# Two LoRA products as 64-row tiles in two PSUM banks, and the last output tile's second half in two pieces

## What was changed

Preparation: both products are issued at step 0, as products with 64 rows each, the decay into bank 6 from rows 0 to 63 and the rate into bank 7 from rows 64 to 127. The zero halves of the weights and their memsets go. As bank 7 also holds the recurrence, its product of slot 1 now waits until ScalarE has read the rate of the pair being prepared. Gate: the last tile has three pieces (512, 256 and 256 columns) for products, gate operations and squares; the last piece's product goes to bank 0.

```diff
+        PIECES = [(t, n, slice(n * 512, (n + 1) * 512)) for t in range(NT - 1) for n in range(2)]
+        PIECES += [(NT - 1, 0, slice(0, 512)), (NT - 1, 1, slice(512, 768)), (NT - 1, 1, slice(768, 1024))]
+        def pieces_of(t):
+            return [(x, n, cols) for x, (tile, n, cols) in enumerate(PIECES) if tile == t]
+        def gate_bank(x):
+            return (4, 5, 6, 7, 4, 5, 6, 7, 0)[x]
+        def sq_bias_count(x):
+            return sum(cols.stop < D for _, _, cols in PIECES[:x + 1])
...
 # GpSimd
-            pool.memset(lora_w[0][64:128, 0, :], 0.0).then_inc(zeros_ready, 1)
-            pool.memset(lora_w[0][0:64, 1, :], 0.0).then_inc(zeros_ready, 1)
...
-            pool.wait_ge(z_mm, NJ)
-            chain(pool.memset(lora_w[1][64:128, 0, :], 0.0))
-            pool.memset(lora_w[1][0:64, 1, :], 0.0).then_inc(zeros_ready, 1)
...
 # ScalarE, slot step 1
-                        act.activation(iclr, bank(6), ACT.Sigmoid, bias=a0).then_inc(aa_ready, 1)
+                        act.activation(iclr, bank(7), ACT.Sigmoid, bias=a0).then_inc(aa_ready, 1)
...
 # ScalarE, end
-                for n in range(2):
-                    half = slice(n * 512, (n + 1) * 512)
-                    act.wait_ge(gate_pre, 2 * t + n + 1)
+                for x, n, half in pieces_of(t):
+                    act.wait_ge(gate_pre, x + 1)
                     act.activation(gate[t % 2][:, half], gate[t % 2][:, half], ACT.Sigmoid).then_inc(gate_ready, 1)
                 table(SQRT)
...
+                for x, n, half in pieces_of(t):
+                    act.wait_ge(h_ready, 3 * NT + x + 1)
+                    act.activation(out_rows[t % 2][:, half], h_res[:, t, half], ACT.Square, accum_out=ss4[:, x:x + 1]).then_inc(sq_ready, 1)
...
 # VectorE, end
-                for n in range(2):
...
+                for x, n, half in pieces_of(t):
+                    dve.wait_ge(gate_mm, x + 1)
+                    dve.scalar_tensor_tensor(out=gate[t % 2][:, half], in0=bank(gate_bank(x))[:, 0:half.stop - half.start], scalar=rs3[:, t:t + 1], in1=gate_b[:, half], op0=ALU.mult, op1=ALU.add).then_inc(gate_pre, 1)
+                    dve.wait_ge(gate_ready, x + 1)
                     chain(dve.tensor_tensor(gate[t % 2][:, half], ple_proj[:, t, half], gate[t % 2][:, half], ALU.mult))
                     dve.tensor_tensor(h_res[:, t, half], h_res[:, t, half], gate[t % 2][:, half], ALU.add).then_inc(h_ready, 1)
+                for x, n, half in pieces_of(t)[:-1]:
+                    dve.wait_ge(sq_ready, x + 1)
...
 # TensorE, slot
                     if 1 <= k < 7:
+                        if k == 1:
+                            pe.wait_ge(aa_ready, min(q + 3, NP))
                         pe.wait_ge(s_ready, 7 * q + k)
                         pe.matmul(bank(7)[:, P * (k % 4):P * (k % 4) + P], step_mat[:, k, :], state[:, k, :], start=True, stop=True).then_inc(seq_mm, 1)
...
-                        pe.matmul(bank(6), lora_w[q > 0][:, 0, cols], z[:, 12, :], start=True, stop=True).then_inc(prep_mm, 1)
+                        for n, rows in enumerate((slice(0, 64), slice(64, 128))):
+                            pe.matmul(bank(6 + n), lora_w[q > 0][rows, n, cols], z[rows, 12, :], start=True, stop=True).then_inc(prep_mm, 1)
                     if step == 1:
                         pe.wait_ge(sg_ready, q + 1)
-                        pe.matmul(bank(6), lora_w[q > 0][:, 1, cols], z[:, 12, :], start=True, stop=True).then_inc(prep_mm, 1)
...
 # TensorE, end
-            def gate_product(t, n):
+            def gate_product(x):
+                t, n, cols = PIECES[x]
...
+                if x >= 4:
+                    pe.wait_ge(gate_pre, min(x - 3, 4))
```

More of the change, by code:

```diff
@@ L279, in hybrid_trunk @@
         ss3, rs3 = small[:, 152:156], small[:, 156:160]
-        ss4, rs4, sq_bias = small[:, 160:168], small[:, 168:172], small[:, 172:176]
+        ss4, rs4, sq_bias = small[:, 176:185], small[:, 168:172], small[:, 172:176]
         rms_eps = small[:, 26:27]
@@ L674, in copy @@
                 return pool.tensor_scalar(out, in_, 1.0, 1.0, ALU.mult, ALU.mult)
-            pool.memset(lora_w[0][64:128, 0, :], 0.0).then_inc(zeros_ready, 1)
-            pool.wait_ge(zeros_ready, 1)
-            pool.memset(lora_w[0][0:64, 1, :], 0.0).then_inc(zeros_ready, 1)
-            pool.wait_ge(zeros_ready, 2)
             for n, b in enumerate(shift_buf):
                 pool.memset(b[:, 0:1], 0.0).then_inc(zeros_ready, 1)
-                pool.wait_ge(zeros_ready, n + 3)
+                pool.wait_ge(zeros_ready, n + 1)
             def slot(k, prep):
@@ L706, in _ @@
                 mask(h)
-            pool.wait_ge(z_mm, NJ)
-            chain(pool.memset(lora_w[1][64:128, 0, :], 0.0))
-            pool.memset(lora_w[1][0:64, 1, :], 0.0).then_inc(zeros_ready, 1)
-            pool.wait_ge(zeros_ready, 5)
             for u in range(4 * NH):
@@ L1019, in _ @@
                     act.wait_ge(out_stored[t % 2], 32 * (t // 2))
-                for n in range(2):
[L1021 to L1026, removed]
+                for x, n, half in pieces_of(t):
+                    act.wait_ge(h_ready, 3 * NT + x + 1)
+                    act.activation(out_rows[t % 2][:, half], h_res[:, t, half], ACT.Square, accum_out=ss4[:, x:x + 1]).then_inc(sq_ready, 1)
+                act.wait_ge(sq_ready, x + 1)
+                act.wait_ge(sq_bias_ready, sq_bias_count(x - 1))
+                act.activation(rs4[:, t:t + 1], ss4[:, x:x + 1], ACT.Sqrt, scale=1.0 / D, bias=sq_bias[:, t:t + 1]).then_inc(root_ready, 1)
         @block.vector
@@ L1126, in _ @@
                                          in1=h_hi[:, k, :].bitcast(F32), op0=ALU.mult, op1=ALU.subtract).then_inc(hf_lo, 1)
-            dve.wait_ge(zeros_ready, 4)
+            dve.wait_ge(zeros_ready, 2)
             for j, (n, kind, what) in enumerate(jobs):
@@ L1398, in _ @@
                     dve.tensor_tensor(h_res[:, t, half], h_res[:, t, half], gate[t % 2][:, half], ALU.add).then_inc(h_ready, 1)
-                dve.wait_ge(sq_ready, 2 * t + 1)
-                dve.tensor_scalar(sq_bias[:, t:t + 1], ss4[:, 2 * t:2 * t + 1], 1.0 / D, RMS_EPS, ALU.mult, ALU.add).then_inc(sq_bias_ready, 1)
+                for x, n, half in pieces_of(t)[:-1]:
+                    dve.wait_ge(sq_ready, x + 1)
+                    if half.start == 0:
+                        dve.tensor_scalar(sq_bias[:, t:t + 1], ss4[:, x:x + 1], 1.0 / D, RMS_EPS, ALU.mult, ALU.add).then_inc(sq_bias_ready, 1)
+                        dve.wait_ge(sq_bias_ready, sq_bias_count(x))
+                    else:
+                        dve.scalar_tensor_tensor(out=sq_bias[:, t:t + 1], in0=ss4[:, x:x + 1], scalar=1.0 / D, in1=sq_bias[:, t:t + 1], op0=ALU.mult, op1=ALU.add).then_inc(sq_bias_ready, 1)
                 dve.wait_ge(root_ready, t + 4)
@@ L1440, in slot @@
                             pe.wait_ge(lora_in, 48)
-                            pe.wait_ge(zeros_ready, 2)
                         if q == 1:
                             pe.wait_ge(lora_in, 96)
-                            pe.wait_ge(zeros_ready, 5)
-                        pe.matmul(bank(6), lora_w[q > 0][:, 0, cols], z[:, 12, :], start=True, stop=True).then_inc(prep_mm, 1)
+                        for n, rows in enumerate((slice(0, 64), slice(64, 128))):
+                            pe.matmul(bank(6 + n), lora_w[q > 0][rows, n, cols], z[rows, 12, :], start=True, stop=True).then_inc(prep_mm, 1)
                     if step == 1:
                         pe.wait_ge(sg_ready, q + 1)
-                        pe.matmul(bank(6), lora_w[q > 0][:, 1, cols], z[:, 12, :], start=True, stop=True).then_inc(prep_mm, 1)
                     if step == 2:
@@ L1807, in gate_product @@
                     pe.wait_ge(ple_ready, KE + 2 * NT)
-                if t >= 2:
-                    pe.wait_ge(gate_pre, 2 * (t - 2) + n + 1)
+                if x >= 4:
+                    pe.wait_ge(gate_pre, min(x - 3, 4))
                 for k in range(KD):
-                    if t == 0 and n == 0:
+                    if x == 0:
                         pe.wait_ge(gw_lo_ready, k // 2 + 1)
                     half, row = divmod(k, KD // 2)
-                    hi, lo = (x[half][:, row, n * 512:(n + 1) * 512] for x in (gate_hi, gate_lo))
-                    for x, (rows, w) in enumerate(((n3_hi, hi), (n3_hi, lo), (n3_lo, hi))):
-                        ins = pe.matmul(bank(4 + 2 * (t % 2) + n), rows[:, t, k, :], w, start=(k == 0 and x == 0), stop=(k == KD - 1 and x == 2))
+                    hi, lo = (w[half][:, row, cols] for w in (gate_hi, gate_lo))
+                    for i, (rows, w) in enumerate(((n3_hi, hi), (n3_hi, lo), (n3_lo, hi))):
+                        ins = pe.matmul(bank(gate_bank(x))[:, 0:cols.stop - cols.start], rows[:, t, k, :], w, start=(k == 0 and i == 0), stop=(k == KD - 1 and i == 2))
                 ins.then_inc(gate_mm, 1)
@@ L1829, in _ @@
             ple(PLE_BEFORE[1])
-            gate_product(0, 0)
```

(7 more changed lines are left out.)

## The program it belongs to

```python
z = rms_norm(h) @ w_in                      # 512 x 3328, token-shifted in the RWKV columns
w_log = -softplus(-(w0 + tanh(w_lo) @ w2)) - 0.5     # w_lo: 512 x 64, w2: 64 x 512
decay = exp(-exp(w_log))
a = sigmoid(a0 + a_lo @ a2)                          # a_lo: 512 x 64, a2: 64 x 512
k = k * (1 + (a - 1) * k_a)
y = rwkv7_recurrence(r, decay, k, v, -kk, kk * a)    # 8 heads of 64, chunks of 64 tokens
...                                                  # attention, w_out, mixture of experts
gate = sigmoid(rms_norm(h) @ Wg + bg)                # 512 x 1024 @ 1024 x 1024
h = h + gate * (p @ Wp)
out = rms_norm(h)
```

## Baseline

| | |
|---|---|
| median of 3 runs | 837.08 us (836.54 to 837.36) |
| the profiled execution's own time | 835.57 us |
| its span | 833.8 us |
| TensorE matmul busy | 739.0 us (89%) |
| VectorE busy | 316.5 us (38%) |
| ScalarE busy | 284.0 us (34%) |
| chain that ended last | PE 61%, DMA 16%, DVE 8%, ACT 7% |

### Profiler output for the unedited kernel

The page is one execution under the profiler, slowest core; times in us unless marked ns, Lnnn a source line. Parts: engine busy times, 40 slices in busy tenths (PEclk is TensorE's granted clock), DMA queues, the critical chain, the costliest instruction groups (busy, mean ns, idle before and its releaser), DMA issues.

```text
span 833.8 us, 11348 instructions
## 1 busy us (share of the span) xinstructions
PE 739.0 (89%) x4690; PEld 525.3 (63%) x4690; DVE 316.5 (38%) x640; ACT 284.0 (34%) x505; POOL 71.8 (9%) x102
## 2 busy tenths in 40 slices
PE   2999999998898998999889998999987796967993
PEld 2877777965687887879744466555554353533783
DVE  3333342556455565673411172211211111124556
ACT  5422334147483755654402020110100000124364
POOL 0000010044010100000000001111111100000000
PEclk9999999999999999999989998999998988997997
DMA  8233241110000000002191792999999999986002
GB/s 284 99 101 101 75 129 53 50 53 25 1 1 2 1 2 1 1 5 98 64 392 56 315 377 87 411 420 418 421 420 421 419 420 422 415 362 253 1 26 75
DMA packets 41445, 151.61 MB, mean 182 GB/s; under 512 B 5936, under 2 KB 19888, under 8 KB 28336
## 3 DMA queue, kind: packets, MB, share of 16 engines
q1 hardware_dynamic: 36784, 142.39, 43.3%
q0 software_dynamic: 4608, 8.46, 2.7%
HBM read 146.67 MB, written 12.62 MB: 191 GB/s over the span
## 4 chain that ended last, share of the span: by engine, by line
PE 61%; DMA 16%; DVE 8%; ACT 7%; issue 4%; SPq 3%; DVEq 0%; POOL 0%; ACTq 0%; POOLq 0%
PE psum L1479 11%; DMA arena<-w_in 11%; PE psum L1736 8%; PE psum L1648 7%; PE psum L1592 4%; PE psum L1752 3%; DMA arena<-p_in 3%; PE psum L1475 3%; PE psum L1549 2%; PE psum L1816 2%; PE psum L1601 2%; PE psum L1801 2%; SPq L601 2%; PE psum L1678 2%; ACT L780 1%
## 5 line engine op out<-in xcount | busy, mean ns | idle before, releaser
L1736 PE MATMUL psum<-arena 128*64 128x256 f32 x1024 | 123.4, 403 | 23.1 <-DMA arena<-w_in 22.0
L1479 PE MATMUL psum<-parts 128*128 128x512 f32 x528 | 126.3, 399 | 3.5 <-DVE parts L1125 2.2
L1736 PEld LDWEIGHTS psum<-arena 128*64 128x64 f32 x1024 | 77.8, 146 | 73.6 <-DMA arena<-w_in 29.0
L1479 PEld LDWEIGHTS psum<-parts 128*128 128x128 f32 x528 | 99.8, 190 | 29.0 <-issue 8.4
L971 ACT ACTIVATE arena<-psum,arena 128x256 f32<-128x256 f32 x16 | 7.6, 473 | 170.4 <-PE psum L1736 170.4
L1752 PE MATMUL psum<-arena 128*64 128x512 f32 x256 | 58.5, 599 | 7.6 <-ACT arena L973 7.6
L1648 PE MATMUL psum<-arena 128*128 128x512 f32 x128 | 58.6, 611 | 4.8 <-DMA arena<-w_out_in 4.8
L1322 DVE SCALAR_TENSOR_TENSOR arena<-psum,arena 128x256 f32<-128x256 f32 x16 | 7.7, 484 | 142.1 <-ACT arena L971 142.1
L1198 DVE COPY_PREDICATED arena<-arena,psum 128x512 f32<-128x512 uint32 x40 | 29.3, 733 | 63.4 <-PE psum L1601 54.5
L1120 DVE TENSOR_TENSOR parts<-arena,parts 128x2048 fp32r<-128x2048 f32 x13 | 29.8, 2293 | 61.7 <-ACT parts L843 61.7
L1592 PE MATMUL psum<-arena 128*128 128x128 f32 x320 | 43.0, 278 | 6.0 <-ACT arena L906 3.1
(11 more groups left out here) (246 smaller groups left out, 1038.8 us busy)
## 6 DMA issues: line engine op xcount, KB each, us to landing
arena<-w_in SPq DMA_DIRECT2D x64, 1024.0 KB, 24.1
arena<-w2e_in SPq DMA_DIRECT2D x32, 1024.0 KB, 25.7
arena<-w_in_in SPq DMA_DIRECT2D x13, 1024.0 KB, 5.7
arena<-w_out_in SPq DMA_DIRECT2D x2, 2048.0 KB, 8.3
arena<-gate_w_in SPq DMA_DIRECT2D x4, 1024.0 KB, 21.8
arena<-y_rows SPq DMA_DIRECT2D x8, 512.0 KB, 6.7
arena<-x_in SPq DMA_DIRECT2D x4, 512.0 KB, 4.9
arena<-bias_in SPq DMA_DIRECT2D x8, 256.0 KB, 2.9
```

The source lines that it names most:

```text
L1479: ins = pe.matmul(zb, w[:, n % 2, k, c:c + P], h[:, k, :], start=first, stop=last)
L1736: ins = pe.matmul(bank(2 + s)[64 * e:64 * e + 64, m * DE:(m + 1) * DE], x_slot_t[s][:, k, 64 * e:64 * e + 64], sb[w][:, e, k, :], start=(k ...
```

## Measured

Change in run time: +0.38%.

The kernel takes 839.43 us (median of 9 runs, 838.05 to 841.23) against 837.08 us (9 runs, 834.0 to 839.19). The ratio is 1.0038 with a 95% interval of 1.0024 to 1.0052, that is 2.0 to 4.4 us slower, with 3.2 us in the middle of it; the two medians themselves lie 2.35 us apart. 837.9 us and "within 0.2%" were forecast, with a range up to 839.4 us.

The account below looks back on a forecast made before the run. The prediction took a VectorE-ScalarE chain, not TensorE, to bound the last tile, and the projection to be TensorE-bound. Terms +1.3 - 1.0 + 0.6 - 0.1 = +0.8 us gave 837.9 us, range 836.2 to 839.4.

Parts of the forecast that it names:

- the tail: Last gate tile: cutting its second half into quarters delays the table load 1.2 us, a third square adds 0.1: +1.3 us.
- the preparation's term: Preparation of the pairs: -1.0 us for pairs 0 and 1, +0.6 for pairs 2 and 3, -0.1 for memsets.
- Who sets the end: Last tile: TensorE is not the limit, its last products end at 820.94 us; a chain alternating between VectorE and ScalarE is.
- The third square: Last gate tile: one more square for the additional piece, claimed to add about 0.1 us.
- Side by side saves TensorE 0.5 us a pair: Preparation: two 64-row products together take 1.1 us, against 2 x about 0.86 us for full products.
- Pair 1 would gain the full 0.5 us: Pair 1's preparation: no recurrence in the slot, so it gets the saving; with pair 0, -1.0 us.
- Pairs 2 and 3, +0.3 us each: Their preparation: the recurrence's product of slot 1 waits for the rate's sigmoid, giving back +0.3 us each, +0.6 in all.
- Pair 0 in the projection, -0.5 us: Pair 0's preparation in the TensorE-bound projection: it gets the side-by-side saving of about 0.5 us.
- the memsets, -0.1 us: Ahead of the attention: memsets gone, claimed to save 0.1 us.

## Looking back

### Why the prediction was wrong

The main cause of the slower kernel is the finer cutting of the last gate tile on VectorE and ScalarE: it made that tile's chain 1.42 us longer in the changed kernel (12.76 against 11.34 us), and 1.48 us with the gate's part of the change alone, while with only TensorE's last products cut the same way the tile took 11.32 us, as before. The second cause is a new wait for the rate's sigmoid in the solves of pairs 1 and 2, 0.8 us each, which turned the preparation from a gain into a loss of 0.6 to 0.8 us.

The time was forecast as the time before, +1.3 us for the tail and -0.5 us for the preparation: 837.9 us. Measured in the trace after were about +1.6 us for the tail and +0.8 us for the preparation. With the preparation alone, the stretches gave +0.56 us. What failed is the preparation's term. Side by side, the two 64-row products were to shorten the solve of pair 0 by all that TensorE saves, 0.5 us, and it became 0.09 us shorter; and the wait was to leave the next two solves 0.3 us longer each, and they became 0.62 and 0.63 us longer. These two steps are 1.1 us of the miss. The time came out 0.03 us above the range that was forecast, so it was close in number, but the sign of the preparation was wrong.

The parts in the trace after are the attention's earlier start (-0.39 us), the solve of pair 0 (-0.09), the solves of pairs 1 and 2 (+0.62 and +0.63), the three gate tiles ahead of the last (+0.2) and the last tile (+1.42): +2.4 us. The medians differ by 2.35 us, but the interval runs from 2.0 to 4.4 us, and the two parts of the change by themselves moved the median by 0.6 and 1.3 us, so that agreement is closer than the runs can show.

- **Who sets the end (right).** The forecast said that TensorE runs ahead there. With TensorE's last products alone in pieces of 256 columns the last tile took 11.32 us, as before.
- **The tail, +1.3 us (right in mechanism and nearly in size).** One half's chain cut into two quarters was to reach the table load 1.2 us later; measured 5.48 - 4.21 = 1.27 us. The third square was put at 0.1 us and took 0.18 (from the table load to the root 2.84 us against 2.66). What the sum left out is 0.07 us in each of the three tiles before, where VectorE has a new wait on its own partial sum: from the first tile's first gate operation to the last tile's it took 26.6 us in both traces with the gate's part, 26.4 in the six without. The page "VectorE: DVE Perf Modes" of the Trainium skill, section "The TRN2 errata — SBUF-src ops pay a fixed extra latency per instruction", says that VectorE and ScalarE operations that read SBUF pay a fixed extra cost per instruction. The trace agrees: a VectorE operation took 0.69 us for 512 columns and 0.42 us for 256, so two halves cost 0.84.
- **Side by side saves TensorE 0.5 us a pair (right on TensorE).** The pair takes 1.05 us to the next product's start and begins 0.09 us later, against two times 0.86 us for the products with zeros. A single 64-row product takes 1.05 us too, so the second is free. Going into and out of the 64-row shape costs 0.28 us, which the forecast did not price by itself; a pair pays it once, and two separate products pay it twice. With two separate 64-row products and no new wait each of the two solves took 53.50 us against 52.86. The Trainium skill, page "TensorEngine Tiling (Array Packing)", section "Key Properties", says that changing the tiling mode drains TensorE. The trace agrees: the 128-row weights behind the 64-row products begin to load only with their own product, and behind the 128-row product before the change they began 0.43 us ahead of it.
- **Pair 1 would gain the full 0.5 us (wrong).** It is prepared in pair 0's solve, and that stretch shrank by 0.09 us (48.74 or 48.75 us in the three traces with the old products, 48.55 to 48.65 in the five with the new). TensorE saved its work and then waited, because the chain runs over the table load, the decay's sigmoid (L811), VectorE's scan behind it (L1092) and VectorE's update behind the scan (L1203). In the changed kernel's timeline:

```profile
228.86 0.69 ACT L811 ACTIVATE arena<-psum,arena 128x512 f32<-128x512 f32 x1
...
229.64 1.23 DVE L1092 TENSOR_TENSOR_SCAN arena<-arena 128x512 f32<-128x512 f32 x1 [0.81 <-ACT arena L811]
...
230.78 0.71 DVE L1203 COPY_PREDICATED arena<-arena,psum 128x512 f32<-128x512 uint32 x1
...
231.55 0.66 PE L1596 MATMUL psum<-arena 128*128 128x128 f32 x4 [0.37 <-DVE arena L1203]
```

- **Pairs 2 and 3, +0.3 us each (right in mechanism, half in size).** They are prepared in the solves of pairs 1 and 2. The rate was forecast to be read 1.9 us after the decay's sigmoid starts; it was (330.90 to 332.78). The cost was 0.62 and 0.63 us. The sum compared the late start with 331.15, where the old product's modelled end lies, but the products behind it had started at 330.99, and it left out that the pair begins 0.09 us later. With the recurrence's product moved to the bank that is free earlier, each solve took 52.68 us, 0.8 us less than with the wait. That is only 0.2 us less than before the change: here too VectorE's update behind the scan takes back most of what TensorE saves. With the square merely put behind the rate's sigmoid each solve took 52.89 us. The trace before:

```profile
330.04 1.11 PE L1448 MATMUL psum<-arena 128*128 128x512 f32 x2
...
330.99 0.60 PE L1587 MATMUL psum<-arena 128*128 128x128 f32 x4
```

- **Pair 0 in the projection, -0.5 us, and the memsets, -0.1 us (about right).** The attention began 0.39 us earlier in the one trace after. The start itself moves more than that from execution to execution (171.6 to 174.0 us over eight traces), and goes with the granted clock in the projection's first products, which fell to half in six traces and stayed full in two. Among traces alike in this the stretch from the projection's first product to the attention shrank by 0.5 us: 152.8 us in two traces with the old products, 152.2 to 152.3 in four with the new where it fell, and 151.2 against 150.7 where it stayed full. What of it is the memsets was not tried.

Not counted as the change's: the profiled execution after ran 40 products around 210 us at a granted clock of 0.50, the level of 1.2 GHz, and lost 1.38 us. A fall stood there in six of the eight traces, also with the gate's part alone and with only the last products in pieces, where that stage is as before. It was absent in the kernel before and with the side-by-side products for pairs 0 and 1 only. One pair of traces would have put it down to the change. Whether the change makes such falls more frequent is open. The stretch from the output projection to the last tile grew by 1.1 us in the one trace after. Of that 0.2 us comes with the gate's part, as said; with only the last products in pieces the same stretch took 404.80 us and with the gate's part alone 402.50 us, against 402.87 before, so the rest is within what single executions differ by. The solve of pair 3, where nothing is prepared, was 0.24 us longer in the trace after; in the six traces of parts it took 52.87 to 53.02 us against 52.97 before, so that is left out of the sum as well, and its cause is open.

### What to carry to other kernels

Before cutting a stage's last piece finer, look at which engines' chain ends it: here 256 columns fewer saved only 0.27 us an operation, and a whole further round of four operations was bought. Before booking TensorE's saving as time, look at what TensorE waits for next: here 0.5 us saved on it gave 0.1 to 0.2 us, as VectorE's update came last. Where a product moves to a bank that other work uses, price the wait by the reading engine's queue, not by the product: everything ahead of that read (here a sigmoid and a square) comes with it, and putting the square behind the read gave 0.6 us back. A single 64-row product among 128-row ones cost 0.28 us more than the same work with zeros here, and its partner in the other half of the rows came free.

### What the runs showed of the hardware

Two products of 64 rows and 512 columns, in different halves of the rows and different banks, took as long as one (1.05 us to the next start). A single one took 0.19 us longer than a full 128-row product with zeros (1.05 against 0.86 us) and started 0.09 us later behind a 128-row one. Pieces of 256 columns cost TensorE little: 144 matmuls, 48 of them half as wide, took 27.79 us where 120 full ones took 27.48. The granted clock fell around 210 us, down to 0.50, in two kernels that are the same up to there as the kernel before, where it did not fall; ahead of it TensorE had stood 1.19 and 0.83 us in waits, with and without the fall. The stretch from the attention's start to there took 38.5 us without the fall and 39.9 to 40.1 us with it. One and the same kernel took 834.7 to 835.0 us in three executions with a mean granted clock of 0.965 and 839.0 to 839.7 us in seven with 0.959 to 0.961.
